# Expert weights in 16 KB rows a partition, moved in 2 MB transfers

### Which function is being tuned?

```python
def moe(h, router_w, router_b, w1, b1, w2, b2):      # 256 tokens of 1024 float32, 32 experts, top 4
    ...
    def expert_block(args):
        tok, gt, e = args
        a = hf[tok] @ w1[e] + b1[e]                     # [., 1024] @ [1024, 2048]
        a_glu = jnp.minimum(a[:, ::2], SWIGLU_LIMIT)
        a_lin = jnp.clip(a[:, 1::2], -SWIGLU_LIMIT, SWIGLU_LIMIT)
        act = a_glu * jax.nn.sigmoid(SWIGLU_ALPHA * a_glu) * (a_lin + 1)
        return (act @ w2[e] + b2[e]) * gt[:, None]      # [., 1024] @ [1024, 1024]
    ...
def reference(x, ...):
    ...
        h = rms_norm(x, mix_norm_g[l])
        proj = h @ w_in[l]                              # [256, 1024] @ [1024, 2560]
        ...                                             # gMLP heads and differential attention
        x = x + jnp.concatenate([g_out, d_out], axis=-1) @ w_out[l]
        x = x + moe(rms_norm(x, ffn_norm_g[l]), router_w[l], router_b[l],
                    w_mlp1[l], b_mlp1[l], w_mlp2[l], b_mlp2[l])
    return rms_norm(x, final_norm_g)
```

### Which lines change?

An expert's w_mlp1 comes in four transfers of 2 MB, each with two adjacent rows (16 KB together) in a partition; w_mlp2 comes in two transfers of 2 MB, each with four adjacent rows (16 KB) in a partition. Chunk k of the contraction therefore holds rows 256v + 2p + r (k = 2v + r). The gather and the turns of x take every second column of x to match, and router_w and the ffn gain are loaded in the same order. The columns of w_mlp1 that one `up` matmul reads are runs of 4 adjacent floats out of every 8, so that the swiglu's output has the order that the new rows of w_mlp2 need; VectorE reads them from PSUM with a stride to match. Transfers of 1 MB stay where a chunk goes to a space of its own, and the last 2 MB of the last expert are split in two halves.

```diff
-    w1_d = a["w_mlp1"].rearrange("l e (k p) n -> (l e) p k n", p=P)
-    w2_d = a["w_mlp2"].rearrange("l e (k p) n -> (l e) p k n", p=P)
+    router_w_d = a["router_w"].rearrange("l (v p r) n -> p (l v) (r n)", p=P, r=W1_ROWS)
+    w1_d = a["w_mlp1"].rearrange("l e (v p r) n -> (l e) p v (r n)", p=P, r=W1_ROWS)
+    w2_d = a["w_mlp2"].rearrange("l e (v p r) n -> (l e) p v (r n)", p=P, r=W2_ROWS)
+    def chunk_cols(k):
+        v, r = divmod(k, W1_ROWS)
+        return slice(P * W1_ROWS * v + r, P * W1_ROWS * (v + 1), W1_ROWS)
+    def up_cols(row, i, j):
+        v, r = divmod(4 * i + 2 * j, W2_ROWS)
+        return row.rearrange("p (v q r x) -> p v q r x", v=KC // W2_ROWS, q=P, x=4)[:, v, :, r // 2, :]
...
+        def load_w1(eng, e, v):
+            k = W1_ROWS * v
+            return eng.dma_start(flat(w1[:, k:k + W1_ROWS, :]), of_expert(w1_d, e, v)).then_inc(w1_in[k], 16)
+        def load_w2(eng, e, v):
+            k = W2_ROWS * v
+            return eng.dma_start(flat(w2[:, k:k + W2_ROWS, :]), of_expert(w2_d, e, v)).then_inc(w2_in[v], 16)
...
-            with sp.Fori(5, EXPERTS) as e:
-                for u in range(UNITS):
-                    sp.wait_ge(units_used, e * UNITS + (u + 1 - UNITS))
-                    load_unit(sp, e, u).then_inc(unit_in[u], 16)
+            with sp.Fori(5, EXPERTS - 1) as e:
+                for v in range(U1 // W1_ROWS):
+                    sp.wait_ge(units_used, e * UNITS + (W1_ROWS * v + W1_ROWS - UNITS))
+                    load_w1(sp, e, v)
+                for v in range(U2):
+                    sp.wait_ge(units_used, e * UNITS + (U1 + v + 1 - UNITS))
+                    load_w2(sp, e, v)
...
-                v.tensor_scalar(glu, up_ps[:, :, 0::2], LIMIT, None, ALU.min).then_inc(glu_ready, 1)
-                v.tensor_scalar(lin, up_ps[:, :, 1::2], LIMIT, -LIMIT, ALU.min, ALU.max).then_inc(lin_ready, 1)
+                v.tensor_scalar(by_chunk(glu), up_out(0), LIMIT, None, ALU.min).then_inc(glu_ready, 1)
+                v.tensor_scalar(by_chunk(lin), up_out(1), LIMIT, -LIMIT, ALU.min, ALU.max).then_inc(lin_ready, 1)
...
-                            last = mm(gather_ps[:, k, :], h_parts[t][:, part, k * P:(k + 1) * P], hot[:, t, :],
+                            last = mm(gather_ps[:, k, :], h_parts[t][:, part, chunk_cols(k)], hot[:, t, :],
...
-                            c = 512 * (2 * i + j)
-                            last = mm(up_ps[64 * j:64 * j + 64, i, :], gathered_t[:, u, :], weights[:, c:c + 512],
-                                      start=False, stop=(u == LAST))
+                            last = mm(up_ps[64 * j:64 * j + 64, i, :], gathered_t[:, k, :], up_cols(weights, i, j),
+                                      start=False, stop=(k == LAST))
```

More of the change, by code:

```diff
@@ L26 @@
 SLOTS = 64
+W1_ROWS, W2_ROWS = 2, 4
 MAX_EXTRA = (TOKENS * TOP_K - 1) // SLOTS
@@ L62, in hybrid_block_kernel @@
     w_out_d = a["w_out"].rearrange("l (k p) n -> p (l k) n", p=P)
-    router_w_d = a["router_w"].rearrange("l (k p) n -> p (l k) n", p=P)
-    w1_d = a["w_mlp1"].rearrange("l e (k p) n -> (l e) p k n", p=P)
-    w2_d = a["w_mlp2"].rearrange("l e (k p) n -> (l e) p k n", p=P)
+    router_w_d = a["router_w"].rearrange("l (v p r) n -> p (l v) (r n)", p=P, r=W1_ROWS)
[7 more added lines that the diff above has]
+        return row.rearrange("p (v q r x) -> p v q r x", v=KC // W2_ROWS, q=P, x=4)[:, v, :, r // 2, :]
     ctx = ExitStack()
@@ L168, in hybrid_block_kernel @@
         rel_row = v_sb[0:HEADS, 1, 0:REL]
-        VR = 25
+        VR = 17
         vec_rows = sb("vec_rows", [VR, P])
         vec_cols = sb("vec_cols", [P, VR])
-        mix_g, ffn_g = vec_cols[:, 0:8], vec_cols[:, 8:16]
-        gmlp_g, subln_g, sgu_b = vec_cols[:, 16:20], vec_cols[:, 20:21], vec_cols[:, 21:25]
+        mix_g, ffn_g = vec_cols[:, 0:8], sb("ffn_g", [P, KC])
+        gmlp_g, subln_g, sgu_b = vec_cols[:, 8:12], vec_cols[:, 12:13], vec_cols[:, 13:17]
         lam_rows = sb("lam_rows", [1, 4, QK])
@@ L226, in hybrid_block_kernel @@
         rel_stored, rel_loaded, stored = sem("rel_stored"), sem("rel_loaded"), sem("stored")
-        U1, U2 = KC, 4
+        U1, U2 = KC, KC // W2_ROWS
         UNITS = U1 + U2
-        unit_in = [sem(f"unit_in{u}") for u in range(UNITS)]
+        w1_in = [sem(f"w1_in{k}") for k in range(U1)]
+        w2_in = [sem(f"w2_in{v}") for v in range(U2)]
+        w2_end_in = sem("w2_end_in")
+        ffn_in = sem("ffn_in")
         first_w2_in = [sem(f"first_w2_in{v}") for v in range(U2)]
@@ L269, in hybrid_block_kernel, with flat, load_w1_chunk, of_expert @@
         block = ctx.enter_context(nc.Block())
+        def flat(tile):
+            return tile.rearrange("p k n -> p (k n)")
         def load_first_w2(eng, e, v):
[L273 to L295, removed]
+            return eng.dma_start(flat(first_w2[v]), w2_d[e, :, v, :]).then_inc(first_w2_in[v], 16)
+        def load_w1_chunk(eng, e, k, dst=None):
+            v, r = divmod(k, W1_ROWS)
+            return eng.dma_start(w1[:, k, :] if dst is None else dst, w1_d[e, :, v, r * 2 * D:(r + 1) * 2 * D])
+        def of_expert(src, e, v):
+            if isinstance(e, int):
+                return src[e, :, v, :]
+            return src[ds(e, 1), :, v, :].rearrange("e p n -> (e p) n")
+        def load_w1(eng, e, v):
[4 more added lines that the diff above has]
+            return eng.dma_start(flat(w2[:, k:k + W2_ROWS, :]), of_expert(w2_d, e, v)).then_inc(w2_in[v], 16)
+        def used_by(e, k):
+            return e * UNITS + k + 1
         W_IN_ORDER = [3, 2, 4, 1, 0]
@@ L315, in _ @@
                         sp.dma_start(b1_raw[part * EXPERTS:(part + 1) * EXPERTS, :], a["b_mlp1"][0]).then_inc(b1_in, 16)
-                    sp.dma_start(router_w[:, :, :], router_w_d).then_inc(router_in, 16)
+                    sp.dma_start(router_w[:, :, :].rearrange("p (v r) n -> p v (r n)", r=W1_ROWS), router_w_d).then_inc(router_in, 16)
                     sp.dma_start(router_b[:, :], bass.AP(a["router_b"].tensor, 0, [[0, P], [1, EXPERTS]])).then_inc(router_in, 16)
             sp.wait_ge(rel_stored, 16)
-            for u in range(U1 - 2):
-                load_unit(sp, 0, u).then_inc(unit_in[u], 16)
+            for v in range(LAST // W1_ROWS):
+                load_w1(sp, 0, v)
             for s in range(2):
@@ L329, in _ @@
             sp.dma_start(win_slot(2), w_out_d[:, :, 0:512]).then_inc(win_in[2], 16)
-            load_unit(sp, 0, LAST - 1).then_inc(unit_in[LAST - 1], 16)
-            load_unit(sp, 1, LAST).then_inc(unit_in[LAST], 16)
+            load_w1_chunk(sp, 0, LAST - 1).then_inc(w1_in[LAST - 1], 16)
+            load_w1_chunk(sp, 1, LAST).then_inc(w1_in[LAST], 16)
             sp.wait_ge(zv_done, TT)
@@ L335, in _ @@
             sp.wait_ge(heads_done, 1)
-            for v in range(U2 // 2, U2):
-                load_first_w2(sp, 0, v)
+            load_first_w2(sp, 0, 1)
             sp.wait_ge(b1_split, 1)
             sp.wait_ge(sgu_turned, 1)
-            for u in range(U1, UNITS):
-                load_unit(sp, 1, u).then_inc(unit_in[u], 16)
+            for v in range(U2):
+                load_w2(sp, 1, v)
             sp.wait_ge(zu_done, TT)
-            for v in range(U2 // 2):
-                load_first_w2(sp, 0, v)
+            load_first_w2(sp, 0, 0)
@@ L350, in _ @@
             sp.wait_ge(mixed_done, 3)
-            for u in (0, 1):
-                load_second_w1(sp, u)
+            sp.dma_start(win_space[:, WIN:2 * WIN], w1_d[1, :, 0, :]).then_inc(second_w1_in[0], 16)
             sp.wait_ge(router_done, TT)
-            sp.dma_start(first_last_w1, w1_d[0, :, LAST, :]).then_inc(first_last_in, 16)
+            load_w1_chunk(sp, 0, LAST, first_last_w1).then_inc(first_last_in, 16)
             sp.wait_ge(h_low, 2 * TT)
[L356 to L361, removed]
@@ L362, in _ @@
-            for u in range(EARLY, LAST):
-                sp.wait_ge(units_used, u + 1)
-                load_unit(sp, 1, u).then_inc(unit_in[u], 16)
+            load_w1_chunk(sp, 1, 2, second_w1[2]).then_inc(second_w1_in[2], 16)
+            sp.wait_ge(units_used, used_by(0, 1))
+            load_w1(sp, 2, 0)
+            sp.wait_ge(units_used, used_by(0, 2))
+            load_w1_chunk(sp, 2, 2).then_inc(w1_in[2], 16)
+            for k in range(EARLY, LAST):
+                sp.wait_ge(units_used, used_by(0, k))
+                load_w1_chunk(sp, 1, k).then_inc(w1_in[k], 16)
@@ L365, in _ @@
             for v in range(U2):
-                sp.wait_ge(units_used, U1 + v + 1)
+                sp.wait_ge(units_used, used_by(0, U1 + v))
                 load_first_w2(sp, 2, v)
-            sp.wait_ge(units_used, UNITS + EARLY)
+            sp.wait_ge(units_used, used_by(1, EARLY - 1))
             sp.dma_start(b2_sb, a["b_mlp2"][0]).then_inc(late_in, 16)
             sp.dma_start(final_g, bass.AP(a["final_norm_g"].tensor, 0, [[0, P], [1, D]])).then_inc(late_in, 16)
-            for u in range(EARLY, U1):
```

(126 more changed lines are left out.)

### What does the profiler show before the change?

One profiled execution on the slowest core, in us unless ns is written; L12 is line 12 of the kernel. 1 busy time (PEld: TensorE's weight loads), 2 busy tenths in 40 slices (PEclk: granted clock), 3 DMA queues, 4 the chain that ended last, 5 costly groups with the idle time before them and its releaser, 6 DMA issues.

```text
span 1082.3 us, 14661 instructions
## 1 busy us (share of the span) xinstructions
PE 981.5 (91%) x5763; PEld 393.3 (36%) x5763; DVE 207.3 (19%) x583; ACT 157.3 (15%) x277; POOL 36.8 (3%) x39
## 2 busy tenths in 40 slices
PE   9999989999999998888888888888888988888895
PEld 7655543333333333323333333322333333332332
DVE  1164442111111111101111111100111111110012
ACT  1142401111111111011111101101111110110113
POOL 5300300000000000000000000000000000000000
PEclk9999989999999999999999999999999999999999
DMA  9968379999999999999999999999999999999994
GB/s 310 403 250 327 124 305 358 400 417 421 416 417 417 417 418 417 418 418 419 419 417 417 417 418 417 417 418 418 419 419 417 418 417 418 417 416 419 419 418 195
DMA packets 82891, 422.71 MB, mean 391 GB/s; under 512 B 7820, under 2 KB 8872, under 8 KB 50008
## 3 DMA queue, kind: packets, MB, share of 16 engines
q1 hardware_dynamic: 81736, 421.05, 96.1%
q10 hardware_dynamic: 1008, 1.33, 0.3%
q0 software_dynamic: 128, 0.05, 0.0%
HBM read 421.35 MB, written 1.05 MB: 390 GB/s over the span
## 4 chain that ended last, share of the span: by engine, by line
PE 42%; DMA 29%; SPq 24%; issue 2%; DVE 2%; ACT 1%; DVEq 0%; ACTq 0%
DMA w<-in_w_mlp 28%; SPq L295 23%; PE ps L1233 14%; PE ps L1249 10%; PE ps L1277 3%; PE ps L1200 3%; PE ps L1020 3%; PE ps L1046 3%; PE ps L1123 3%; PE ps L988 2%; PE ps L1109 1%; ACT v_sb L626 1%; DMA win_space<-in_w_in 1%; PE ps L1212 0%; PE ps L1191 0%
## 5 line engine op out<-in xcount | busy, mean ns | idle before, releaser
L1233 PE MATMUL ps<-w,v_sb 128*64 128x512 f32 x2016 | 466.2, 600 | 60.1 <-DMA w<-in_w_mlp 59.1
L1233 PEld LDWEIGHTS ps<-w,v_sb 128*64 128x64 f32 x2016 | 136.3, 136 | 372.8 <-issue 221.0
L1249 PE MATMUL ps<-w_ring,v_sb 128*64 128x512 f32 x928 | 205.5, 595 | 21.3 <-ACT v_sb L626 21.2
L933 DVE COPY pick_now<-pick 96x64 bf16 (+1 forms) x31 | 5.9, 191 | 718.7 <-PE ps L1233 718.7
L1249 PEld LDWEIGHTS ps<-w_ring,v_sb 128*64 128x64 f32 x928 | 66.2, 137 | 142.0 <-issue 139.9
L622 ACT ACTIVATE feat_t<-feat_t 128x512 f32<-128x512 f32 x32 | 20.2, 631 | 521.7 <-DVE feat_t L886 521.7
L1277 PE MATMUL ps<-win_space 64*128 64x512 f32 x256 | 63.6, 615 | 1.0 <-issue 0.8
L628 ACT ACTIVATE win_space<-ps 128x512 f32<-128x512 f32 x32 | 19.1, 597 | 233.6 <-PE ps L1249 233.6
L1200 PEld LDWEIGHTS ps<-win_space,spare 128*128 128x128 bf16 x768 | 40.3, 99 | 23.7 <-issue 23.6
L1200 PE MATMUL ps<-win_space,spare 128*128 128x64 bf16 x768 | 48.5, 195 | 0.0
L1200 PE MATMUL ps<-win_space 128*128 128x64 bf16 x768 | 48.2, 194 | 0.0
(11 more groups left out here) (217 smaller groups left out, 512.5 us busy)
## 6 DMA issues: line engine op xcount, KB each, us to landing
w<-in_w_mlp SPq DMA_DIRECT2D x252, 1024.0 KB, 20.4
w_ring<-in_w_mlp SPq DMA_DIRECT2D x116, 1024.0 KB, 23.7
win_space<-in_w_in SPq DMA_DIRECT2D x5, 2048.0 KB, 16.3
win_space<-in_w_mlp SPq DMA_DIRECT2D x8, 1024.0 KB, 6.4
attn_space<-in_w_mlp SPq DMA_DIRECT2D x6, 1024.0 KB, 8.5
win_space<-in_w_out SPq DMA_DIRECT2D x2, 2048.0 KB, 8.4
x_sb<-in_x SPq DMA_DIRECT2D x2, 512.0 KB, 3.9
feat_t<-in_w_mlp SPq DMA_DIRECT2D x1, 1024.0 KB, 4.7
```

Of the source, the lines that this page charges most:

```text
L1233: last = mm(up_ps[64 * j:64 * j + 64, i, :], gathered_t[:, u, :], weights[:, c:c + 512], start=False, stop=(u == LAST))
L1249: last = mm(y_ps[64 * j:64 * j + 64, :], act_t[:, 2 * i + b, 64 * j2:64 * j2 + 64], (first_w2[c // 4][:, c % 4] if outside else w2[:, c]) ...
```

### How fast was the old version?

| of the kernel before | value |
|---|---|
| median of three executions | 1086.33 us (1084.07 to 1086.97) |
| the profiled execution, its span | 1082.3 us |
| TensorE (PE) busy | 981.5 us, 91% |
| VectorE (DVE) busy | 207.3 us, 19% |
| ScalarE (ACT) busy | 157.3 us, 15% |
| moved by DMA | 422.71 MB, mean 391 GB/s over the span |
| packets of the DMA engines | 82891, of them 50008 under 8 KB |
| rate in 200 to 1050 us | 417 to 418 GB/s, DMA share 1.02 |
| `up` matmuls, line 1233 | x2016, 466.2 us busy |
| `down` matmuls, line 1249 | x928, 205.5 us busy |

### Faster or slower?

The edit saved 1.1% of the run time.

The changed kernel took 1073.54 us (median of four executions, 1070.64 to 1075.98), the kernel before beside it 1085.20 us. The ratio is 0.989, with a 95% interval of 0.986 to 0.992. In a second comparison on another occasion it took 1071.27 us against 1086.48 us, a ratio of 0.988 (0.985 to 0.991). The profiled executions have spans of 1082.3 and 1068.6 us, 13.7 us apart.

The account below looks back on a forecast made before the run. The prediction took the DMA engines to set the time where the change acts. It counted 19 us off for the rate and about 3 us against, chiefly for waiting in pairs, giving 1070 us, range 1059 to 1088.

Parts of the forecast that it names:

- The rate: Weight stream: 16 KB rows, at an estimated fixed 11 ns a row, lift 418 to 430 GB/s; at most 25 us off, 19 counted.
- Waiting in pairs: TensorE frees and gets w_mlp1 chunks in pairs: 1.7 us at the first reload, 1.7 us at the end; together about 3 us.
- The stride: Strided w_mlp1 columns slow the `up` matmuls; at half as long again, an expert needs 33 us, the kernel ends near 1190 us.

### Why was the prediction right, and what it left out?

**The main cause.** The changed kernel took 1073.54 us where the kernel before took 1085.20 us, because the same weights come in fewer and longer rows. The 16 DMA engines limit the stream of weights, and each row costs an engine a fixed time on top of its bytes. The changed kernel takes 29.36 us an expert where it was 30.12 us, and with its transfer sizes but the old rows of 8 and 4 KB it took 30.12 us again. An engine brings 128 rows an expert with rows of 8 and 4 KB, 80 with w_mlp1 alone put back to 8 KB (29.66 us), and 48 in the changed kernel (29.36 us). From 128 to 80 rows that is 9.6 ns a row, from 80 to 48 rows 9.4 ns: one line through all three. From the first load that waits for TensorE (the first reload) to the last landing of w_mlp1 this is worth 22.9 us.

Taking 48 rows of 9.5 ns off the 29.36 us leaves 28.9 us for 12.58 MB, an estimate of 435 GB/s for rows without end. The Trainium skill ("DMA: Bandwidth & Descriptors", section "Where 436 GB/s comes from") puts the ceiling of the fabric at 435 GB/s; this case's rates, at most 429 GB/s over a long stretch, agree with it. The same page's section "Why small descriptors are slow (HBM only)" tells of a fixed cost of about 3 cycles a packet, by the clock of 850 MHz an estimate of 3.5 ns, and of 32 bytes of descriptor an operation. The 9.5 ns measured here is more, and the measurement decides.

**The rate.** The prediction reasoned that a row has a fixed cost. It took 11 ns a row from short windows of the kernel before and put 16 KB rows at 430 GB/s; measured are 9.5 ns and 428 to 429 GB/s. Of a ceiling of 25 us it counted 19 us; the traces show 22.9 us. The mechanism held, and the term was 4 us too small.

**Waiting in pairs.** TensorE now frees and gets the chunks of w_mlp1 in pairs. The prediction counted about 3 us against the change for it, in the main 1.7 us at the first reload and 1.7 us at the end. The first reload waits 1.7 us longer after the start of `up`, and the rest of the span after the last landing is 1.0 us longer. The kernel with the transfers and waits of the change but short rows took 1087.49 us against 1084.20 us for the kernel before, 3.3 us more (0.9 to 5.5 us by the interval), which agrees.

**The stride.** The strongest way to a slower kernel that the prediction named, strided columns that slow the `up` matmuls, did not come: 13.74 us for 64 matmuls against 13.73. The swiglu's first operation on VectorE takes 679 ns against 680. The Trainium skill ("Advanced Engine Details and Errata", section "SBUF Cachelines") says that SBUF needs at least two hits on a line of 16 bytes for the full rate; runs of four floats have them, and the trace of `up` agrees. No run here read single floats at that stride.

**The step that is missing.** The prediction had the stream of transfers starting 1.7 us later; it starts 8.2 us later. The other 6.5 us come from the load of the relative bias of the attention (512 KB in rows of 1 KB on the queue of ScalarE), which shares the engines with the first 6 MB of w_mlp1. In the changed kernel it landed in 20.6 us instead of 15.0, and TensorE sat idle 4.25 us for it. With only the first six chunks of w_mlp1 put back to 8 KB rows it landed in 15.1 us, and the kernel took 1066.45 us, against 1071.27 us for the changed kernel beside it. That the total came near (1070 us was forecast, in a range of 1059 to 1088, and 1073.54 us measured) is in part luck. Forecast was -19 + 3 = -16 us. Against that, the profiled runs show 3.9 us more gain from the rate, 0.3 us less for the pairs, and 6.5 us of delay that was not seen, which is -13.7 us. The two pairs of medians differ by -11.7 and -15.2 us.

Why longer rows delay the other load was tested only by their length. An estimate fits: if an engine takes one row of each queue in turn, the 32 rows of 1 KB that an engine has to bring go out beside 32 rows of 8 KB, 4.2 MB over all engines, but of 16 KB rows all 24 that an engine has, 6.3 MB, come first. The 2.1 MB between are 5 us at the 411 GB/s that 30 to 40 us of the kernel before show; 5.6 to 6 us were measured. That one row makes a turn is assumed. The Trainium skill ("DMA: Bandwidth & Descriptors", section "Queues, rings and completion order") describes such turns between queues packet by packet. The kernel with short rows in transfers of 2 MB, where the bias landed in 15.3 us, agrees in that a turn is shorter than a transfer.

### What carries over to other kernels?

Where the DMA engines are busy throughout and the consumer has slack, count the rows an engine must bring: here each cost 9.5 ns beyond its bytes, so that going from 8 and 4 KB to 16 KB gave 2.5% of the streaming time, while halving the number of 1 MB transfers gave nothing. Before lengthening the rows of a stream, look for small, urgent loads that share the engines with it, and keep the rows short while such a load is under way: with the first six chunks alone in 8 KB rows the kernel took 1066.45 us, the best of all here. In a stream that is limited by transfers, a delay before the first reload is paid in large part at the end: of 7.2 us, 4.2 were left at the last landing, and the medians differ by 4.8 us.

### What did the runs show of the hardware that was not expected?

- A load in 1 KB rows on one queue took 5.6 to 6 us longer because another queue's rows were 16 KB and not 8 KB, with the bytes of both the same.
- After the 4.25 us in which TensorE sat idle, the granted clock in 40 to 50 us was 0.83 (a mean of time at 2.4 and at 1.2 GHz; it was 1.00 in the kernel before), and 0.50, which is 1.2 GHz, in 48 to 50 us. Four matmuls took 3.19 us for 1.72. In a repeat of the changed kernel TensorE sat idle 4.66 us, and the clock in 40 to 50 us was 0.71.
- The clock also fell where TensorE had not been idle. With the first six chunks of w_mlp1 in 8 KB rows it was 0.59 in 274 to 278 us, after 32 matmuls of `down` and eight matmuls on 32 partitions, and 64 `up` matmuls took 14.86 us for 13.74. The kernel before shows 0.64 in these 4 us, while the changed kernel, with the same matmuls in the same order, stays at 1.00. What decides it stays open.
- The share of the issuing queue in the chain of waits fell from 24% to 0% with the number of transfers, at the same time per expert (30.12 us): it was no cost.
